# Hybrid retention and forgetting-attention block: the second adaLN product summed on VectorE instead of GpSimd

## The edit

The step list gets 32 steps "ada2": the first right behind the take of `rq`, then one behind every two other steps, so that the last stands ahead of the take of `fq`, before those of `v`. VectorE does the arithmetic of each: a product with the activated condition in the first four, a fused multiply-add (`scalar_tensor_tensor`, one 128x1024 block into its accumulator) in the other 28. ScalarE passes over these steps. GpSimd only issues the 32 loads, still into two buffers, each load waiting for the VectorE step that read the buffer last.

```diff
--- before.py
+++ after.py
@@ -103,6 +103,7 @@
     return jobs
 
 
+ADA2 = 4 * KT
 FP_FIRST = 6
 DOWN_EACH = FT // 2
 RING_OUTS = {"rk0": 2, "rkA": 1, "rkB": 1, "rq": 1, "rg": 1, "gr": 1, "gf": 1, "fq": 1, "ff": 1, "rowsum": 1, "mix": 1,
@@ -214,6 +215,10 @@
                 self.steps += frees[:-1] + takes + frees[-1:]
 
 
+        first = self.steps.index(("take", ("rq", 0), 0)) + 1
+        for i in range(ADA2):
+            self.steps.insert(first + 3 * i, ("ada2", i, 0))
+
         self.loads = []
         for step in self.steps:
             if step[0] == "split":
@@ -388,7 +393,6 @@
         XG = [(0, 3), (3, 6), (6, 9)]
         ADA1P_STEPS = 2 * (KT - ADA_DVE) - 1
         START_UNITS = 2 * (TT + 1)
-        ADA2 = 4 * KT
         block = ctx.enter_context(nc.Block())
 
         def piece_source(piece):
@@ -549,21 +553,10 @@
             def load2(i):
                 k, q = i // 4, i % 4
                 pool.dma_start(ada2[:, i % 2, :], ada_w[0][k * P:(k + 1) * P, (2 + q) * D:(3 + q) * D]).then_inc(s_ada2[i % 2], 16)
-            load2(0)
-            load2(1)
             for i in range(ADA2):
-                k, q = i // 4, i % 4
-                pool.wait_ge(s_ada2[i % 2], 16 * (i // 2) + 16)
-                dst = acc2[:, q * D:(q + 1) * D]
-                if k == 0:
-                    times_c(dst, ada2[:, i % 2, :], k).then_inc(acc2_step, 1)
-                else:
-                    times_c(ada2[:, i % 2, :], ada2[:, i % 2, :], k).then_inc(acc2_step, 1)
-                    pool.wait_ge(acc2_step, 4 + 2 * (i - 4) + 1)
-                    pool.tensor_tensor(dst, dst, ada2[:, i % 2, :], ALU.add).then_inc(acc2_step, 1)
-                if i + 2 < ADA2:
-                    pool.wait_ge(acc2_step, i + 1 if k == 0 else 4 + 2 * (i - 3))
-                    load2(i + 2)
+                if i >= 2:
+                    pool.wait_ge(acc2_step, i - 1)
+                load2(i)
             pool.wait_ge(ff_sum, 1)
             pool.dma_start(negf_rows, ff_z[:, :]).then_inc(s_negf, 16)
             pool.dma_start(causal[:, :], k_causal).then_inc(s_causal, 16)
@@ -919,12 +912,14 @@
                 return ring_bank(job, i), ring_free[(plan.ring[job] + i) % RING]
 
             for step in steps[1:]:
+                if step[0] == "ada2":
+                    continue
                 if step[0] == "split":
                     hi_part(step[1])
                     continue
                 if step[0] == "ada_parts":
 
-                    act.wait_ge(acc2_step, 4 + 2 * (ADA2 - 4))
+                    act.wait_ge(acc2_step, ADA2)
                     for q in range(4):
                         act.activation(acc2_hi[:, q * D:(q + 1) * D], acc2[:, q * D:(q + 1) * D], ACT.Copy).then_inc(acc2_parts, 1)
                     continue
@@ -1135,6 +1130,19 @@
                 if step[0] == "split":
                     lo_piece(step[1])
                     continue
+                if step[0] == "ada2":
+
+                    i = step[1]
+                    k, q = i // 4, i % 4
+                    dve.wait_ge(s_ada2[i % 2], 16 * (i // 2) + 16)
+                    o, a = acc2[:, q * D:(q + 1) * D], ada2[:, i % 2, :]
+                    if k == 0:
+                        dve.tensor_scalar(o, a, cact[:, 0:1], None, ALU.mult).then_inc(acc2_step, 1)
+                    else:
+                        dve.wait_ge(acc2_step, i - 3)
+                        dve.scalar_tensor_tensor(out=o, in0=a, scalar=cact[:, k:k + 1], in1=o, op0=ALU.mult,
+                                                 op1=ALU.add).then_inc(acc2_step, 1)
+                    continue
                 if step[0] == "forget":
 
                     dve.wait_ge(ff_exp, 1)
```

## What the kernel has to compute

```python
mod = silu(c) @ ada_w + ada_b                     # 1 x 6144
sh1, sc1, g1, sh2, sc2, g2 = split(mod, 6)
h = modulate(rms_norm(x, norm1_w), sh1, sc1)      # needs the first two blocks of mod
rq, rk, rv, rg, fq, fk, fv, ff, gr, gf = split(h @ w_in)
ro = retention(rotary(rq), rotary(rk), rv)
y_ret = silu(rg) * group_rms(ro)
y_fox = forgetting_attention(fq, fk, fv, log_sigmoid(ff + b_f))
merged = sigmoid(gr) * (y_ret @ ret_proj) + sigmoid(gf) * (y_fox @ fox_proj)
x = x + g1 * (merged @ w_out)                     # from here on: the other four blocks
h2 = modulate(rms_norm(x, norm2_w), sh2, sc2)
x = x + g2 * ((silu(h2 @ w_gate) * (h2 @ w_up)) @ w_down)
return rms_norm(x, norm_f_w)
```

## The kernel as it stood

| | |
|---|---|
| median of 3 runs | 703.77 us (703.71 to 705.13) |
| profiled execution, span of its slowest core (7) | 703.2 us; no time of its own beside this span is given |
| spans of the 8 cores | 686.8 to 703.2 us |
| mean granted TensorE clock, die 0 and die 1 | 0.915 and 0.914 |
| PE busy | 590.7 us (84%) |
| DVE (VectorE) busy | 471.3 us (67%) |
| ACT (ScalarE) busy | 319.9 us (45%) |
| POOL (GpSimd) busy | 237.4 us (34%) |
| GpSimd's 32 loads of the adaLN blocks | 512 KB each, 4.3 us from issue to landing, 0.6 us for GpSimd to issue |
| products and sums of those blocks on GpSimd | 1.6 to 2.0 us and 3.04 us each |
| DMA engines' busy share | 60% from 84 to 268 us; 98 to 99% from 550 to 650 us |

### Profiler output for the unedited kernel

One profiled execution on the slowest core, in us unless ns is written; L12 is line 12 of the kernel. 1 busy time (PEld: TensorE's weight loads), 2 busy tenths in 40 slices (PEclk: granted clock), 3 DMA queues, 4 the chain that ended last, 5 costly groups with the idle time before them and its releaser, 6 DMA issues.

```text
span 703.2 us, 7141 instructions; the slowest of 8 cores (686.8 to 703.2 us)
## 1 busy us (share of the span) xinstructions
PE 590.7 (84%) x2702; PEld 485.4 (69%) x2702; DVE 471.3 (67%) x456; ACT 319.9 (45%) x415; POOL 237.4 (34%) x157
## 2 busy tenths in 40 slices
PE   0756899658686858999999999999999787999976
PEld 0645776545665647888788888888888675877754
DVE  0579699999888878642666545413545769978874
ACT  3944531242223134642355543313445446867673
POOL 0398369999799993000101011000112300000000
PEclk9956899688698998999999999999999988999997
DMA  7995767535666654801346454502656999999990
GB/s 228 284 261 167 181 195 196 146 122 170 213 191 176 178 158 130 247 23 44 91 144 188 110 151 137 170 1 70 168 151 157 274 256 313 317 312 278 314 318 32
DMA packets 79824, 127.69 MB, mean 182 GB/s; under 512 B 6304, under 2 KB 37280, under 8 KB 79664
## 3 DMA queue, kind: packets, MB, share of 16 engines
q1 hardware_dynamic: 73488, 106.05, 51.0%
q0 software_dynamic: 5856, 21.04, 10.5%
q10 hardware_dynamic: 448, 0.16, 0.1%
HBM read 126.66 MB, written 0.57 MB: 181 GB/s over the span
## 4 chain that ended last, share of the span: by engine, by line
PE 48%; DVE 18%; DMA 14%; issue 10%; POOL 5%; ACT 5%; SPq 1%; DVEq 0%; ACTq 0%
PE ps L604 15%; PE ps L606 15%; PE ps L605 15%; DVE b_parts L1049 5%; DMA b_ada<-in_ada_w 4%; DVE b_rk_m L1046 3%; ACT b_parts L901 3%; DMA b_raw_tail<-in_w_gate 2%; POOL b_acc1p L546 2%; DVE b_rkT L1049 2%; DMA b_raw_tail<-in_w_down 2%; DMA b_raw_tail<-in_w_up 2%; DMA b_raw<-in_w_down 2%; DMA b_raw<-in_w_in 2%; POOL b_ada L534 2%
## 5 line engine op out<-in xcount | busy, mean ns | idle before, releaser
L1049 DVE TENSOR_TENSOR b_parts<-b_raw,b_parts 128x1024 fp32r<-128x1024 f32 (+1 forms) x102 | 154.8, 1546 | 28.1 <-ACT b_parts L901 27.6
L901 ACT ACTIVATE b_parts<-b_raw 128x1024 fp32r<-128x1024 f32 (+1 forms) x102 | 102.9, 1035 | 71.4 <-issue 37.9
L604 PE MATMUL ps<-b_hT,b_parts 128*128 128x512 f32 (+1 forms) x208 | 86.0, 413 | 3.8 <-DVE b_parts L1049 3.8
L563 POOL TENSOR_TENSOR b_acc<-b_acc,b_ada 128x1024 f32<-128x1024 f32 x28 | 85.2, 3041 | 2.2
L605 PE MATMUL ps<-b_hT,b_parts 128*128 128x512 f32 (+1 forms) x208 | 83.8, 403 | 0.0
L606 PE MATMUL ps<-b_hT,b_parts 128*128 128x512 f32 (+1 forms) x208 | 83.5, 401 | 0.0
L604 PE MATMUL ps<-b_parts,b_hT 128*128 128x512 f32 x200 | 80.0, 400 | 0.0
L605 PE MATMUL ps<-b_parts,b_hT 128*128 128x512 f32 x200 | 79.5, 398 | 0.0
L606 PE MATMUL ps<-b_parts,b_hT 128*128 128x512 f32 x200 | 79.3, 397 | 0.0
L581 POOL TENSOR_TENSOR b_raw<-b_raw,b_causal 128x1024 f32<-128x1024 f32 x8 | 19.2, 2399 | 172.8 <-DMA b_raw<-negf_rows 171.2
L1049 DVE TENSOR_TENSOR b_parts<-b_raw_tail,b_parts 128x1024 fp32r<-128x1024 f32 x53 | 63.6, 1222 | 13.2 <-ACT b_parts L901 12.3
(11 more groups left out here) (220 smaller groups left out, 1247.5 us busy)
## 6 DMA issues: line engine op xcount, KB each, us to landing
b_raw<-in_w_in SPq DMA_DIRECT2D x56, 512.0 KB, 5.2
b_ada<-in_ada_w POOLq DMA_DIRECT2D x32, 512.0 KB, 4.3
b_raw_tail<-in_w_up SPq DMA_DIRECT2D x17, 512.0 KB, 14.1
b_ada<-in_ada_w SPq DMA_DIRECT2D x8, 1024.0 KB, 15.7
b_raw_tail<-in_w_gate SPq DMA_DIRECT2D x15, 512.0 KB, 15.1
b_raw_tail<-in_w_down SPq DMA_DIRECT2D x14, 512.0 KB, 14.0
b_raw_early<-in_w_in SPq DMA_DIRECT2D x8, 512.0 KB, 5.9
b_raw<-negf_rows SPq DMA_DIRECT2D x8, 512.0 KB, 5.7
```

The lines of the kernel that those rows point to most:

```text
L563: pool.tensor_tensor(dst, dst, ada2[:, i % 2, :], ALU.add).then_inc(acc2_step, 1)
L604: pe.matmul(o, sh, mh, start=start, stop=False, **kw)
L901: act.activation(parts[:, m % SPLIT, 0, 0:size], raw_at(n)[:, 0:size], ACT.Copy).then_inc(hi_made, 1)
L1049: return dve.tensor_tensor(o, value, f(hi), ALU.subtract)
```

## Forecast, written ahead of the run

VectorE, slowed by GpSimd, was taken to bound the 184 us retention stage: some 84 us saved, 40 added, leaving VectorE 118 against TensorE's 134. With waits the stage was put at about 147, 37 less: 667 us, range 648 to 690.

## Timing with the edit

New time over old: 0.942, so faster.

| | before | after |
|---|---|---|
| median | 704.03 us (703.71 to 705.13) | 662.97 us |
| ratio of the times | | 0.942 (0.9388 to 0.9452) |
| profiled execution, span of its slowest core | 703.2 us (core 7) | 660.1 us (core 4), its time 662.95 us |
| DVE busy | 471.3 us | 416.8 us |
| PE busy | 590.7 us | 589.5 us |

The change made the kernel 41 us faster.

A forecast was written before the change was run, and what follows sets the result against it.

The forecast's parts named there:

- VectorE sets the pace of the stage, because GpSimd slows it.: Retention stage, 84 to 268 us: VectorE busy 162 of 184 us, its SBUF operations slowed by GpSimd's arithmetic.
- The low parts save 33 us: Retention stage: VectorE's 24 low parts of 128x1024 pieces fall from 2.56 to 2.75 us to 1.22, saving about 33 us.
- the keys 21: Retention stage: VectorE's 16 128x512 operations of the keys save 21 us; a 128x512 sum falls from 1.99 to 0.69 us.
- the scalings 12: Retention stage: VectorE's seven scalings of `mix` pieces fall from 3.02 to about 1.25 us each, saving 12 us.
- the rest 18: Retention stage: VectorE's smaller groups of operations save about 18 us, bringing all savings to some 84 us.
- 40 us come on top: VectorE's added work: 28 fused multiply-adds of about 1.3 us and four products of about 0.8 us, 40 us.
- The stage takes about 37 us less, and what is behind it passes the gain on.: Retention stage takes about 147 us, 37 less; behind it TensorE, then the loads set the pace as before.
- VectorE's work falls below TensorE's, so the 40 us of sums are paid for.: Retention stage: VectorE's work, added sums included, falls to about 118 us, below TensorE's 134; neither engine is filled.
- 134 us of TensorE, 114 at full clock.: Retention stage, 84 to 268 us: TensorE's busy time, 134 us at a granted clock of 0.85, 114 at full clock.
- The loads: VectorE sometimes waits for an adaLN block: two buffers, 5 us from request to landing, 6 us between uses.
- The way to slower (744 us): Slowdown belongs to the retention stage, not GpSimd; the added 40 us count in full: 744 us; chance of slower 0.06.

## Afterwards

### Why the prediction was right

**The main cause.** GpSimd's arithmetic read SBUF while VectorE had operations with two inputs in SBUF, and these took about twice as long: 2.56 us for the low part of a 128x1024 piece where it takes 1.22 us alone. With the arithmetic gone from GpSimd the kernel went from 704.03 to 662.97 us. That it is the reading is shown by a run: the kernel before with GpSimd's products and sums replaced by memsets, GpSimd still busy 105 of the stage's 146 us, took 0.898 of the time of before (633.5 us), and VectorE's low parts ran at 1.22 us. In the kernel after, memsets put on GpSimd beside VectorE did not change the time beyond its interval (ratio 0.943, 0.935 to 0.951, against 0.942). Needless products there brought VectorE's low parts to 1.45 us and the kernel back to the time of before (ratio 1.000), in part because they also made the loads of the blocks late.

The Trainium skill, "SBUF — State Buffer", section "Who interferes with whom", says that a VectorE instruction with two SBUF inputs contends with a GpSimd instruction that reads SBUF and not with one that only writes it. These runs agree: the low parts of the main buffer took 1.22 us beside memsets, 1.45 to 2.56 us beside products and sums. It says too that VectorE with at most one SBUF input, outside its two-port modes, does not contend. These traces agree: the 128x512 product of a PSUM bank with the rotary table took 0.69 us after and 0.68 us in the retention stage before:

```profile
L1046 DVE TENSOR_TENSOR b_rk_m<-ps,b_rope 128x512 f32<-128x512 f32 x8 | 5.5, 682 | 0.3
```

**"VectorE sets the pace of the stage, because GpSimd slows it."** It was so. VectorE was busy 162 of 184 us. With its operations at full speed the time from 84 us to the first result of the attention's values fell from 209.0 to 172.8 us on core 4. TensorE's idle time in it fell from 46.7 to 11.2 us, and TensorE's busy time stayed (162.3 and 161.6 us).

**"The low parts save 33 us, the keys 21, the scalings 12, the rest 18; 40 us come on top."** The two traces, over the same VectorE instructions, give 33 us (62.1 to 29.3), 20.5 us (31.5 to 11.0), 12.6 us (21.1 to 8.5) and about 21 us. The added operations took 38.8 us. Taking the speed of an operation from another part of the same trace, where GpSimd did next to nothing, gave every price to within a few us.

**"The stage takes about 37 us less, and what is behind it passes the gain on."** The forecast took the stage as 184 us and expected 147. The stretch with the same 90 VectorE instructions took 141.0 us after, with six of the 28 multiply-adds (7.7 us) still to come behind it. To the first result of the values the kernel after was 40.3 us earlier in the mean of the eight cores (36.2 on core 4), and on core 4 the rest of the kernel took 0.9 us more. The forecast was 667 us, the time 663. The 147 us, though, were not added up from priced terms: they stand 13 us above TensorE's 134, and no row gives these 13.

**"VectorE's work falls below TensorE's, so the 40 us of sums are paid for."** This step missed in its size. It took VectorE's added work for nearly hidden, apart from some waiting, but it was not. With the multiply-adds cut from 1024 to 8 columns, the kernel took 0.916 of the time of before, against 0.942: 18 us less for about 30 us of arithmetic. With GpSimd's arithmetic gone and no step on VectorE in its place it came to 0.898. So the forecast's net 37 us stood for two figures that it did not have: about 72 us for taking the arithmetic off GpSimd, and about 31 us that VectorE's sums and their waits gave back. That the net of the two, 41 us, came out near the forecast is in part luck. The forecast held TensorE's 134 us fixed. TensorE's busy time to the first result of the values was 162.3 us before and 161.6 us after, but 141.2 us with memsets in place of GpSimd's arithmetic and no sums on VectorE.

**"134 us of TensorE, 114 at full clock."** The 114 us were noted but the forecast did not use them. TensorE stayed at a mean granted clock of 0.84 in the stage, between its two levels of 2.4 and 1.2 GHz. With the multiply-adds cut short the clock was 0.97, nearly the same matmuls were busy 145.7 us in place of 161.6, and the idle time was 9.9 us in place of 11.2. So a table of waits does not show where VectorE's added work went: it stands in the profile as lower clock. That the low clock itself cost the time is not shown, and two measurements speak against it. With memsets on GpSimd beside VectorE's full sums the clock was 0.92 and TensorE busy 149.8 us, but it was idle 29.7 us, and the stretch took 179.5 us against 172.8. That run is not clean, since its blocks came later. And in one execution of the kernel after the four cores of die 1 had a mean clock of 0.94 to 0.95, where two others had 0.90 to 0.92 on them, and their spans were 648.5 us in the mean against 652.6. What in VectorE's list sets the length of the stage, and what keeps the clock down, was not isolated.

**The loads.** The prediction allowed for some waiting on two buffers; it was 5.9 us on the slowest core.

**The way to slower (744 us)**, that the slowdown belonged to the stage and not to GpSimd, is out: VectorE ran at 1.22 us in the same stage as soon as GpSimd read nothing.

### What to carry to other kernels

Compare an engine's mean time for one shape between the stretches where its neighbour works and where it is still. A factor of two between them is a sign that the neighbour has a price, and a run in which the neighbour's arithmetic is replaced by writes of the same size shows what it is. It can be larger than the work that the neighbour takes over. Here 163 us of GpSimd arithmetic "for nothing" cost 72 us of the kernel, and doing the work on the loaded engine as one fused operation cost 31. Do not call work hidden because TensorE shows little idle time: read the granted clock of the stretch beside it, and take the price of the work from a run without it. A higher clock by itself was no gain here.

The change is not the only way out of the conflict. With GpSimd's arithmetic left in place and only cut from 1024 to 256 columns the retention stage was 14 us shorter than with the change. The kernel lost it again because TensorE then waited 35.2 us for GpSimd's last sums. Whether these sums could have been asked for later was not tried.

### What the runs showed of the hardware

A VectorE operation could be held up by GpSimd instructions that began after it. Two views of the kernel before, around 129 us (start us, us, engine, ...; GpSimd's spans are rough):

```profile
129.10 3.43 DVE L1049 TENSOR_TENSOR b_aT<-b_raw,b_aT 128x1024 fp32r<-128x1024 f32 x1
132.45 6.21 DVE L1049 TENSOR_TENSOR b_parts<-b_raw,b_parts 128x1024 fp32r<-128x1024 f32 x2
138.58 1.21 DVE L1046 TENSOR_TENSOR b_raw_early<-ps,b_raw_early 128x1024 f32<-128x1024 f32 x1
```

```profile
128.92 0.59 POOL L551 DMA_DIRECT2D b_ada<-in_ada_w  x1 [0.30 <-POOL b_acc L563]
129.53 1.91 POOL L534 TENSOR_TENSOR b_ada<-b_ada,b_small 128x1024 f32<-128x1024 f32 x1
131.52 3.23 POOL L563 TENSOR_TENSOR b_acc<-b_acc,b_ada 128x1024 f32<-128x1024 f32 x1
...
137.66 3.26 POOL L563 TENSOR_TENSOR b_acc<-b_acc,b_ada 128x1024 f32<-128x1024 f32 x1
```

The low part began at 129.10 us, while GpSimd was issuing a load, took 3.43 us where it takes 1.22 alone, and overlapped a product that ran in its usual 1.9 us. (The mean of the 28 products of this shape is 1.98 us; the 1.6 us of the table ahead mixes in 128x256 ones.) The sum behind it took 3.23 us, where the quickest sum of this trace took 2.34, so both engines can lose. The operation at 138.58 us, which has one input in PSUM, took its 1.21 us inside the sum that began at 137.66.

The Trainium skill, "SBUF — State Buffer", says in the section "SBUF: two separate sides" that whichever of the two starts first has the shared port for its whole instruction while the other blocks, and, in "Who interferes with whom", that the order of issue decides who blocks. For the low part above, which began before the product, this trace does not agree, as far as GpSimd's spans can be trusted. Over the eight cores, 55 low parts of 128x1024 in the retention stage began while GpSimd did no arithmetic and then met an instruction of it. Of these, 36 took 3.1 to 3.5 us, and 19 kept their 1.2 us.

The length of GpSimd's instructions mattered. In the arrangement of before, the low parts took 2.56 us beside instructions of 1024 columns and 1.83 us beside 256 columns, while GpSimd's time for all 28 sums rose from 85.2 to 110.4 us, of which 15 us are what four short instructions take more than one long one without any conflict. Beside products of 192 columns, with VectorE's sums in the list as well, the low parts took 1.45 us.
